# A Fourier mixing stage on half of its channel frequencies, with the output weights folded onto their mirrored rows

### What does this kernel compute?

```python
def ada_params(cond, w_mod, b_mod):
    m = jax.nn.silu(cond) @ w_mod + b_mod
    return jnp.split(m[:, None, :], N_MOD, axis=-1)

def fourier_mix(a, w_out):
    B, L, D = a.shape
    ag = a.reshape(B, L, FNET_GROUPS, FNET_GROUP_DIM).astype(jnp.float32)
    f = jnp.fft.fft2(ag, axes=(1, 3), norm="ortho").real
    return f.astype(a.dtype).reshape(B, L, D) @ w_out
...
        sh1, sc1, gt1, sh2, sc2, gt2 = ada_params(c, w_mod[i], b_mod[i])
        a_lat = modulate(h_lat, g_norm_mix[i], sh1, sc1)
        ...
            y_lat = fourier_mix(a_lat, w_fnet_out[j])
        ...
        h_lat = h_lat + gt1 * y_lat
        h_lat = h_lat + gt2 * conv_ffn(modulate(h_lat, g_norm_ffn[i], sh2, sc2),
                                       w_ffn_up[i], w_ffn_conv[i], b_ffn_conv[i], w_ffn_down[i])
```

### What was edited?

The transform over channels is even in the channel frequency for the cosine part and odd for the sine part. The new kernel computes it for half of the frequencies (4 calls of `channel` where there were 8) and doesn't combine cosine and sine. Instead the output weights' second half of each group is mirrored by a matmul with a permutation matrix, and VectorE replaces the unit's two halves by sum and difference with the mirrored rows (`unit_fold`). The output layer multiplies the sine part by the differences (`fnet_waves`, 256 columns) and the cosine part by the sums (`fnet_levels`, 258 columns), and VectorE forms the 512 tokens from the two (`x0_new`). The two frequencies that mirror onto themselves and those beside them are handled by an edge row (`edge_rows`, one more matmul per unit). The sums of three more modulation vectors (GT1, SH2, SC2) go to TensorE (`rows_of`) in place of VectorE, and the order of the loads is new.

```diff
-            def f_sums(t):
-                after(sem("q_new"), t + 1)
-                f = f_buf[:, t, :]
-                q, c = (a.rearrange("p (r i) -> p r i", r=2) for a in (q_buf[:, t % 4, :], ps[:, chan_bank(t), 0:NSIN]))
-                tt(odd_even(f[:, 1:NSIN + 1]), c, q, SUB)
-                tt(odd_even(f[:, NSIN:T][:, ::-1]), c, q, ADD, "f_new")
...
+            def unit_fold(u):
+
+                after(sem("mirrored"), u - U_FNET + 1)
+                halves_ = raw[:, u % RING, :].rearrange("p (g h n) -> p h g n", g=GROUPS, h=2)
+                other = ps[:, MIRROR_BANK, :].rearrange("p (g n) -> p g n", g=GROUPS)
+                tt(halves_[:, 1, :, :], halves_[:, 0, :, :], other, SUB)
+                tt(halves_[:, 0, :, :], halves_[:, 0, :, :], other, ADD, "units_folded")
...
+            def x0_new(m):
+
+                after(unit_used, U_FNET + m + 1)
+                after(sem("q_new"), m + 1)
+                q, p_ = q_buf[:, m % 3, :].rearrange("p (r i) -> p r i", r=2), ps[:, level_bank(m), 1:NSIN + 1].rearrange("p (r i) -> p r i", r=2)
+                tt(odd_even(f_buf[:, 1:NSIN + 1]), p_, q, SUB)
+                tt(odd_even(f_buf[:, NSIN:T][:, ::-1]), p_, q, ADD)
+                stt(xT[:, m, 0:1], ps[:, level_bank(m), 0:1], mod(GT1, m), xT[:, m, 0:1], MUL, ADD)
+                stt(xT[:, m, 1:T], f_buf[:, 1:T], mod(GT1, m), xT[:, m, 1:T], MUL, ADD, "x_new")
...
             for m in range(KT):
-                after(unit_used, U_FNET + m + 1)
-                stt(xT[:, m, :], ps[:, fnet_bank(m), :], mod(GT1, m), xT[:, m, :], MUL, ADD, "x0_new")
-                for i in range(done, done + SUMS_BEHIND[m]):
-                    wm(i)
-                done += SUMS_BEHIND[m]
+                x0_new(m)
+                if m + AHEAD < KT:
+                    unit_fold(U_FNET + m + AHEAD)
...
-            def channel(t):
-                g, mm = divmod(t, 2)
-                after(sem("y_lo"), min(max(2 * g + 2, t + 2), KT))
...
+            def channel(g):
+                after(sem("y_lo"), 2 * g + 2)
                 for f in range(2):
                     for kk in range(2):
                         m = 2 * g + kk
-                        last = three(ps[:, chan_bank(t), f * NSIN:(f + 1) * NSIN], *blk(0, 4 * f + 2 * kk + mm), waves(y_hi, m, f), waves(y_lo, m, f), kk == 0, kk == 1)
+                        last = three(ps[:, chan_bank(g), f * NSIN:(f + 1) * NSIN], *blk(0, 4 * f + 2 * kk), waves(y_hi, m, f), waves(y_lo, m, f), kk == 0, kk == 1)
...
+            def edge_rows(first, n, parts):
+
+                for kk in range(2):
+                    for x_of in parts:
+                        for g in range(GROUPS):
+                            nc.tensor.matmul(ps[g * SB:(g + 1) * SB, EDGE_BANK, first:first + n], edge_col[:, :], x_of(2 * g + kk),
+                                             start=kk == 0 and x_of is parts[0], stop=kk == 1 and x_of is parts[-1])
...
+            def mirror_rows(m):
+
+                u = U_FNET + m
+                after(raw_full[u % RING], 16 * (u // RING + 1))
+                if m == 0:
+                    after(sem("edge_set"), 3)
+                    after(sem("y_lo"), KT)
+                else:
+                    after(sem("units_folded"), m)
+                second = raw[:, u % RING, :].rearrange("p (g h n) -> p h g n", g=GROUPS, h=2)[:, 1, :, :]
+                nc.tensor.matmul(ps[:, MIRROR_BANK, :], mirror[:, :], second, start=True, stop=True).then_inc(sem("mirrored"), 1)
+
+            channel(0)
+            rows_of(SH1, (4, 5))
+            channel(1)
+            rows_of(SH1, (6, 7))
+            after(sem("y_lo"), 6)
+            rows_of(GT1, (0,))
+            channel(2)
+            rows_of(GT1, (1, 2))
+            channel(3)
+            mirror_rows(0)
+            rows_of(GT1, (3,))
...
+            def fnet_waves(m):
+                after(lo_done, U_FNET + m + 1)
+                if m >= 2:
+                    after(sem("x_new"), m - 1)
+                for g in range(GROUPS):
+                    if m == 0:
+                        after(sem("f_lo"), g + 1)
+                    last = three(ps[:, wave_bank(m), 0:HALF], *blk((U_FNET + m) % RING, 2 * g + 1), f_hi[:, g, HALF + 1:FW], f_lo[:, g, HALF + 1:FW], g == 0, g == GROUPS - 1)
+                last.then_inc(sem("wave_mm"), 1)
+
+            def fnet_levels(m):
+                if m == 0:
+                    after(sem("y_lo"), KT + 2)
+                    after(sem("edge_parts"), 3)
+                for g in range(GROUPS):
+                    three(ps[:, level_bank(m), 0:NP], *blk((U_FNET + m) % RING, 2 * g), f_hi[:, g, 0:NP], f_lo[:, g, 0:NP], g == 0, False)
+                nc.tensor.matmul(ps[:, level_bank(m), 0:NP], edge_w[:, m * P:(m + 1) * P], edge[:, :], start=False, stop=True).then_inc(unit_used, 1)
...
-            for m in range(KT):
-                if m >= 5:
-                    after(sem("x0_new"), m - 4)
-                unit_by_output(U_FNET + m, (U_FNET + m) % RING, fnet_bank(m), f_lows if m == 0 else None, given_back(sem("chan_mm"), 1, KT + 1) if m == 0 else None, MOD_TILES.get(m))
...
+            fnet_waves(0)
+            pe.sem_inc(unit_used, 1)
+            mirror_rows(2)
+            rows_of(GT1, (6, 7))
+            fnet_levels(0)
+            after(sem("mod_read"), 2)
+            for m in range(1, KT):
+                fnet_waves(m)
+                if m + 2 < KT:
+                    mirror_rows(m + 2)
+                fnet_levels(m)
+                if m <= 4:
+                    rows_of(SH2, (2 * m - 2, 2 * m - 1))
+                elif m < KT - 1:
+                    if m == 5:
+                        after(sem("mod_read"), 3)
+                    rows_of(SC2, (2 * m - 10, 2 * m - 9))
+            rows_of(SC2, (4, 5, 6, 7))
```

More of the change, by code:

```diff
@@ L74 @@
 Y_ROOT, Y_WIDE = 3, 5
[L75 to L78, removed]
+GROUPS = D // FG
+NP = HALF + 2
+FW = 2 * HALF + 1
 X0_POOL = 4
@@ L101, in folded_cols, with chan_bank, wave_bank, level_bank @@
     return slice(HALF, T) if k % 2 == 0 else slice(0, HALF)
[L104 to L132, removed]
+KEEP_BANK = 0
+EDGE_BANK = 6
+EDGE_FIRST, DC_FIRST = 2, NP + 2
+def chan_bank(g):
+    return g + 1
+def wave_bank(m):
+    return 1 + 2 * (m % 2)
+def level_bank(m):
+    return 2 + 2 * (m % 2)
+MIRROR_BANK = 0
+BY_ROWS = 5 * KT
 ROW_COLS = D // 4
@@ L313, in build @@
         MOD_ORDER = (SC1, SH1, GT1, SH2, SC2, GT2)
+        ROW_PLACES = {SC1: (7, 0), SH1: (7, 1), GT1: (5, 0), SH2: (7, 0), SC2: (5, 1), GT2: (7, 1)}
         def row_place(vv):
[L317 to L321, removed]
+            b, half = ROW_PLACES[vv]
+            return b, slice(half * ROW_COLS, (half + 1) * ROW_COLS)
         def mod_turn(vv):
@@ L527, in load_wm, with load_some @@
                 sp.dma_start(wm_buf(n), a_wmod[MOD_ORDER[i // KT] * KT + i % KT]).then_inc(wm_full[flag], 16)
+            def load_some(first, n):
+                for i in range(first, first + n):
+                    load_wm(i)
             for i in range(2 * KT):
@@ L533, in _ @@
                 if i == 2 * KT - 3:
-                    load_unit(1)
+                    load_unit(U_FNET)
             sp.dma_start(const[:, :], a_const).then_inc(sem("loaded_once"), 16)
-            for u in range(2, RING):
-                load_unit(u)
[L538 to L551, removed]
+            sp.wait_ge(sem("opened"), 2)
+            for j in range(3):
+                rows = a_w[U_FNET:U_UP0].rearrange("m p (g h n) -> h p g m n", g=GROUPS, h=2)[1, 0]
+                sp.dma_start(edge_raw[j::SB, :].rearrange("g (m n) -> g m n", m=KT), rows).then_inc(sem("loaded_parts"), 16)
+            load_unit(U_FNET + 1)
+            load_unit(U_FNET + 2)
+            load_some(2 * KT, 4)
+            sp.wait_ge(sem("edge_set"), 1)
+            load_unit(U_FNET + 3)
+            load_some(2 * KT + 4, 3)
+            sp.wait_ge(sem("seq_mm"), KT)
+            load_some(3 * KT - 1, 5)
+            load_unit(U_FNET + 4)
+            sp.wait_ge(sem("wm_rows"), rows_through(2 * KT + 2))
+            sp.dma_start(xT[:, :, :], a_xt).then_inc(sem("loaded_once"), 16)
+            load_unit(U_FNET + 5)
+            load_some(3 * KT + 4, 4)
+            load_unit(U_FNET + 6)
+            load_some(4 * KT, 3)
+            load_unit(U_FNET + 7)
+            load_some(4 * KT + 3, 5)
+            for u in range(U_UP0, U_UP0 + AHEAD):
+                load_unit(u)
+            u = U_UP0 + AHEAD
             def load_through(first, last):
@@ L642, in _ @@
             ins.then_inc(sem("opened"), 1)
[L643 to L657, removed]
+            low(U_DFT, 0)
+            pool.wait_ge(sem("edge_parts"), 2)
+            nc.gpsimd.tensor_tensor(edge_w[:, :], edge_w[:, :].bitcast(f32), edge_raw[:, :], ADD).then_inc(sem("edge_parts"), 1)
+            low_through(U_FNET, U_FNET + AHEAD)
+            for m in range(KT):
+                low(U_FNET + m + AHEAD, (U_FNET + m + AHEAD) % RING)
+                i = m - 1
```

(159 more changed lines are left out.)

134 lines of the change are left out of this document (62 added, 72 removed).

### Where does the old version spend its time?

One profiled execution on the slowest core, in us unless ns is written; L12 is line 12 of the kernel. 1 busy time (PEld: TensorE's weight loads), 2 busy tenths in 40 slices (PEclk: granted clock), 3 DMA queues, 4 the chain that ended last, 5 costly groups with the idle time before them and its releaser, 6 DMA issues.

```text
span 1450.7 us, 21820 instructions
## 1 busy us (share of the span) xinstructions
PE 1413.7 (97%) x8140; PEld 1156.8 (80%) x8140; DVE 519.9 (36%) x713; ACT 503.0 (35%) x712; POOL 783.5 (54%) x1038
## 2 busy tenths in 40 slices
PE   7989999999999999999999999999999999999997
PEld 5768888888888788888888877877788888888887
DVE  5876332222003832222200368974444222221003
ACT  5334333333124332222211467335443332332122
POOL 1753655554555855455455568562466455455553
PEclk9999999999999999999999999999999999999999
DMA  9963333233222323322322231200123223223221
GB/s 365 400 245 117 116 116 115 87 101 102 90 98 73 105 98 101 101 87 101 101 91 97 73 104 59 87 3 3 60 102 108 95 90 107 93 90 105 95 72 59
DMA packets 45129, 156.44 MB, mean 108 GB/s; under 512 B 5264, under 2 KB 8080, under 8 KB 44944
## 3 DMA queue, kind: packets, MB, share of 16 engines
q1 hardware_dynamic: 45072, 155.63, 31.1%
HBM read 153.51 MB, written 2.10 MB: 107 GB/s over the span
## 4 chain that ended last, share of the span: by engine, by line
PE 84%; DVE 7%; issue 3%; ACT 3%; POOL 2%; DMA 0%; SPq 0%; DVEq 0%; POOLq 0%; ACTq 0%
PE ps L1872 26%; PE ps L1873 26%; PE ps L1874 26%; POOL w_lo L605 1%; DVE tri_p L1298 1%; DVE tri_x L1298 1%; PE ps L2356 1%; ACT w_hi L807 1%; PE ps L1888 0%; DMA x_tok<-tokens 0%; DVE rAR L1301 0%; DVE pads L1298 0%; DVE act_lo L1301 0%; PE ps L2412 0%; DVE rB L1298 0%
## 5 line engine op out<-in xcount | busy, mean ns | idle before, releaser
L605 POOL TENSOR_TENSOR w_lo<-raw,w_hi 128x256 fp32r<-128x256 f32 x932 | 688.1, 772 | 550.6 <-ACT w_hi L807 550.2
L1872 PE MATMUL ps<-act_hi,w_hi 128*128 128x512 f32 x1328 | 521.9, 393 | 3.8 <-DVE act_lo L1301 2.0
L1874 PE MATMUL ps<-act_hi,w_lo 128*128 128x512 f32 x1328 | 516.9, 389 | 0.0
L1873 PE MATMUL ps<-act_lo,w_hi 128*128 128x512 f32 x1328 | 516.8, 389 | 0.0
L807 ACT ACTIVATE w_hi<-raw 128x1024 fp32r<-128x1024 f32 x233 | 245.0, 1054 | 424.2 <-PE ps L1874 402.1
L1872 PEld LDWEIGHTS ps<-act_hi,w_hi 128*128 128x128 f32 x1328 | 249.3, 188 | 63.9 <-issue 5.9
L1874 PEld LDWEIGHTS ps<-act_hi,w_lo 128*128 128x128 f32 x1328 | 249.3, 188 | 52.3
L1873 PEld LDWEIGHTS ps<-act_lo,w_hi 128*128 128x128 f32 x1328 | 249.3, 188 | 52.0 <-issue 1.4
L1872 PE MATMUL ps<-hid_hi,w_hi 128*128 (+2 forms) x584 | 219.2, 375 | 0.0
L1874 PE MATMUL ps<-hid_hi,w_lo 128*128 (+2 forms) x584 | 218.7, 374 | 0.0
L1873 PE MATMUL ps<-hid_lo,w_hi 128*128 (+2 forms) x584 | 218.7, 374 | 0.0
(11 more groups left out here) (298 smaller groups left out, 960.2 us busy)
## 6 DMA issues: line engine op xcount, KB each, us to landing
raw<-weight_units SPq DMA_DIRECT2D x233, 512.0 KB, 3.5
wm_mid<-mod_units SPq DMA_DIRECT2D x18, 512.0 KB, 8.1
wm_ring<-mod_units SPq DMA_DIRECT2D x9, 512.0 KB, 14.8
wm_late<-mod_units SPq DMA_DIRECT2D x8, 512.0 KB, 8.6
wm_early<-mod_units SPq DMA_DIRECT2D x5, 512.0 KB, 8.6
x_tok<-tokens SPq DMA_DIRECT2D x4, 512.0 KB, 5.9
wm_first<-mod_units SPq DMA_DIRECT2D x4, 512.0 KB, 11.3
wm_w<-mod_units SPq DMA_DIRECT2D x4, 512.0 KB, 16.1
```

The source lines that it names most:

```text
L605: ins = nc.gpsimd.tensor_tensor(w_lo[:, slot, c], raw[:, slot, c], w_hi[:, slot, c].bitcast(f32), SUB)
L1872: nc.tensor.matmul(o, wh, xh, start=start, stop=False, **check)
L1873: nc.tensor.matmul(o, wh, xl, start=False, stop=False, **check)
L1874: return nc.tensor.matmul(o, wl, xh, start=False, stop=stop, **check)
```

### What were the times without the change?

| what | before |
|---|---|
| median of 3 runs | 1452.43 us (1451.49 to 1453.11) |
| the profiled execution, its span | 1452.6 us, 1450.7 us |
| TensorE busy (matmul) | 1413.7 us, 97% |
| VectorE, ScalarE, GpSimd busy | 36%, 35%, 54% |
| granted TensorE clock | 0.998 |
| HBM read | 153.51 MB, in the first three fortieths of the span at 365, 400 and 245 GB/s |
| one of the four GpSimd pieces of a unit's low part (L605) | 772 ns |
| first matmul of the feed-forward layer behind the stage | starts at 108.88 us |

### What was expected?

Up to the first feed-forward matmul, TensorE was taken to bound the kernel, with a full DMA close behind. Saving 4.5 us on TensorE and 3 in the tail, put at 7, less 1 for waits, gave 1446 us, range 1439 to 1454.

### What happened to the run time?

Change in run time: +0.89%.

The changed kernel takes 1465.77 us (median of 4, 1461.78 to 1466.74) against 1451.96 us for the kernel before (median of 4 runs in the same series): ratio 1.0089, 95% interval 1.0076 to 1.0101. It is 13.8 us slower; 1446 was forecast, with 1454 as the upper bound. The profiled execution took 1466.74 us, its span is 1465.0 us.

The account below looks back on a forecast made before the run.

Parts of the forecast that it names:

- I take off 1 us for new waits: Whole kernel: 1 us deducted from the summed gain of 7 us, for waits the change adds.
- should just hold: DMA up to the end of the stage: about 31 MB to bring, some 78 us at 409 GB/s, just manageable.
- The prices per matmul: TensorE: 0.12 us per 256-column matmul, 0.23 us per 512-column one, 1.07 us for two tiles of row sums.
- a mirror product: Added TensorE work for the output weights: about 0.98 us per 512-column product, eight of them 7.8 us.
- a unit of the output layer: Pace of mirror product, fold, high part and low part before a unit's matmuls: 5.1 us a unit expected.
- the sum: Whole kernel: 4.5 us saved on TensorE and 3 us in the tail, given as 7 us faster.
- the 4.5 us that the sum had on TensorE: Net TensorE saving before the feed-forward layer: 29 us of work removed, 24.5 us added.
- the tail: From the output layer's end to the feed-forward layer: 3 us back without VectorE's modulation sums before the last residual update.
- The way to the other side: Output layer: chain or load order paces units at 6.5 us, stage 11 us longer, near 1457 us; slower 0.18.

### Why was the prediction wrong?

**The main cause.** The new steps made VectorE and ScalarE wait, early in their in-order programs, for transfers that land late: the constants (issued at 21.08 us, landed 16.01 us later), the edge rows (landed at 36.98 us when the constants alone came earlier) and weight unit 0 (1.99 us of waiting in the changed kernel, 4.09 once the other two were early). Behind the wait for the constants, 10.42 us, stood the first modulation vector; behind the constants and the edge rows stood the edge weights on ScalarE and GpSimd, for which VectorE waited another 4.56 us. The rest of the Fourier stage stood behind both: its low parts started at 43.87 us in place of 31.36. With these three transfers and the edge column's place in the program rearranged, and all the new arithmetic kept, the kernel took 1452.51 us, ratio to before 1.0004 (0.9995 to 1.0014); as changed it took 1465.77 us against 1451.96. The other way round, a wait for the constants put into the kernel before, and nothing else, made it 1465.65 us, ratio 1.0085 (1.0068 to 1.0101).

VectorE's transpose of the first modulation vector shows the order: TensorE had finished its sums at about 33.1 us (32.06 plus 1.07), and the transpose ran at 38.46, behind the edge masks, which read the constants. The Trainium skill, in "TensorE: Matmul & The Clock Gate", section "Architectural detail: the array is 16× 32×32, not 1× 128×128", says that VectorE and ScalarE take their instructions strictly in order; the trace agrees, with those 5.3 us.

**The step that failed.** "I take off 1 us for new waits." The forecast summed the work of TensorE and gave the new steps on other engines a place in the output layer's loop only. It did not ask when the inputs of the edge masks, edge rows and edge column land. For the constants the trace of before had the answer: they were issued at 21.22 us into a DMA that was full and landed 14.9 us later, at about 36 us, while the transpose of the first modulation vector ran at 29.67 us. The row of that transfer (size, us from issue to landing):

```profile
const<-constants SPq DMA_DIRECT2D x1, 224.0 KB, 14.9
```

The term of 1 us measured some 13 us at the start of the stage (1465.77 to 1452.51) and 4.2 more for the residual input, told below: 17.4 us in all.

**Why a late start was not made up.** The forecast said that DMA "should just hold", at the rate of a full DMA (its 31 MB at 409 GB/s are 76 us and not 78, which changes nothing). It did not stay full: the issuing queue is in order too, one of its loads waited 19.0 us for a row sum of the late stage, and from 34 to 54 us it moved 168 GB/s in place of 413, or 4.9 MB less in 20 us. This gap came along with the late start in every run that had one (239 GB/s with the wait alone in the kernel before; 392 with the three transfers rearranged), and was not isolated from it.

**Where the forecast gain went.** The prices per matmul were right: 0.12 us for 256 columns, 1.07 us for two tiles of row sums, 1.02 us for a mirror product where 0.98 was forecast, and a unit of the output layer took 5.28 us (81.58 to 86.86) where 5.1 was forecast. But even counted from the late start nothing was gained: from the low parts to the feed-forward layer it was 77.5 us before and 77.4 after. One piece went into a wait for the residual input, whose transfer was issued at 62.84 us, behind a unit that waited for GpSimd: VectorE stood 6.48 us for it, and TensorE then 3.16 us for VectorE. Issued ahead of five modulation tiles and that unit, the transfer cost no wait, and the kernel took 1448.33 us, against 1452.51 without this step and 1451.72 for the kernel before (ratio 0.9981, 0.9971 to 0.9991). So the change is worth 3.4 us here once its transfers arrive in time, where the sum had 7. (The kernel before was not given a new order of its own.)

The traces of the kernel before and of this best one split the difference. Their rows, before first:

```profile
96.33 0.39 PE L1874 MATMUL ps<-act_hi,w_lo 128*128 128x512 f32 x1
...
33.12 6.25 DVE L1294 SCALAR_TENSOR_TENSOR hid_lo<-ps,small,hid_hi 128x512 fp32r<-128x512 f32 x8 [0.86 <-ACT hid_hi L857]
...
91.16 0.28 PE L2020 MATMUL ps<-edge,edge_w 128*128 128x258 f32 x1
```

The low parts still start 1.8 us late (33.12 against 31.36 us). From there to the last matmul of the output layer it takes 58.0 us against 65.0: 6.9 us saved, more than the 4.5 us that the sum had on TensorE. From there to the feed-forward layer it takes 15.0 us against 12.6: the tail, forecast 3 us shorter, is 2.5 us longer. Together that is the 2.7 us by which the layer starts earlier. That 1446 us lies only 2.3 us below this kernel's time is therefore partly luck: the saving in the middle was put too low, and the tail had the wrong sign. No run isolates either.

**The tail.** Forecast was 3 us back, because VectorE's modulation sums no longer stand ahead of the last residual update. They are gone, but another in-order wait took their place: in the changed kernel VectorE waits 3.30 us for GpSimd's last partial sum of squares, which runs between the low parts of two weight units, and only then makes the last residual update, at 110.71 us. In the kernel with the residual input early too (1448.33 us) it is still there: 3.29 us, and 3.32 us on TensorE. TensorE then runs the sums of squares slower. Two of their starts, in the kernel before and in the changed one:

```profile
102.59 0.39 PE L2010 MATMUL ps<-const,sq_buf 128*128 128x128 f32 x2
102.81 0.39 PE L2009 MATMUL ps<-const,sumsq 128*128 128x128 f32 x2
...
113.24 0.64 PE L2072 MATMUL ps<-const,sq_buf 128*128 128x128 f32 x2
113.66 0.63 PE L2071 MATMUL ps<-const,sumsq 128*128 128x128 f32 x2
```

They start 0.43 us apart in place of 0.22 to 0.23, at a granted clock of 0.50 in place of 1.00 (0.54 in the kernel of 1448.33 us); the eight of them take 1.7 us longer. All this is read from the traces; no run took the wait away.

**The way to the other side.** The prediction named a slower pace of the output layer, 6.5 us a unit, through its loop or the load order, and 1457 us. The sign came out, the mechanism did not: the pace was 5.28 us, and the loss lay ahead of the layer. Load order did matter, at the start of the stage and for the residual input.

### What carries over to other kernels?

When a change gives an engine a new input, find out when it lands, and what stands behind that wait in the engine's program: constants of 224 KB and edge rows of 16 KB, behind 16 tiles in a full queue, arrived at about 37 us, and the stage started 12.5 us late. Sum the work of the busiest engine only after that, for the sum presumes an unchanged start. Before one drops such a change, it is worth putting the small early transfers and the one that ends the longest wait ahead in the queue: here the order of transfers and of one VectorE step, with the arithmetic as it was, turned a ratio of 1.0089 into 0.9981.

### What did the runs show of the hardware?

- Waiting also slowed the work after it. In the changed kernel TensorE stood idle for 3.61 us up to 25.28 us; the matmuls of 256 columns then started 0.12 us apart until 26.30 us, and 0.21 to 0.22 us apart until 28.87 us, at a granted clock of 0.50 from 26.3 to 29.2 us: 1.2 GHz in place of 2.4. The clock was 0.91 on average from 15 to 34 us and 0.66 from 34 to 44 us, time at 1.2 GHz mixed with time at 2.4; in the kernel before it was 1.00 in both. With nothing but the wait for the constants added to the kernel before, it was 0.66 from 34 to 44 us as well.

Two starts of the slower stretch, from the timeline of TensorE in the changed kernel:

```profile
26.52 0.42 PE L1882 MATMUL ps<-hid_hi 128*128 128x256 f32 x1
26.74 0.42 PE L1883 MATMUL ps<-hid_lo,hid_hi 128*128 128x256 f32 x1
```

- For these two transfers the size did not set the delay: 224 KB of constants took 16.01 us from issue to landing behind the modulation tiles, and the 16 KB edge rows, behind the same tiles, issued by 24.6 us, were waited for until 36.98 us in the run that only moved the constants forward.
- Of the 14.3 us by which the span grew, 1.9 came after the feed-forward layer's start. The granted clock was 0.93 from 1000 to 1050 us in the changed kernel and 1.00 there before; it was 0.93 too in two profiles of the experiments (the wait alone in the kernel before; constants and edge rows early, the residual input ahead of one unit) and 1.00 in the other four. Why it falls there stays open.
